# Gating layer and exit of FFN 0: where one conditioning sum and the first third's normalization are done

## The chip, the cores and the metric

The kernel runs on one core of a Trainium2 chip. A core has five engines that run beside each other and meet only at semaphores: TensorE (matrix products; PE in the profile), VectorE (DVE), ScalarE (ACT), GpSimd (POOL) and SyncE (SP), which here only issues DMAs. The metric is the device time of one execution in microseconds (us); less is better.

## The reference, cut to what matters

Two token streams go through two layers: 128 context tokens and 1024 latent tokens, held together as 1152 tokens of width 1024. Layer 0 mixes tokens with a gated MLP, layer 1 with latent attention; each layer is followed by a SwiGLU feed-forward (FFN). Ahead of each half-layer the tokens are RMS-normalized and modulated with a shift and a scale, and behind it the result is gated:

```python
mod = (jax.nn.silu(c) @ ada_w[i] + ada_b[i])          # 6 * 1024 numbers per stream
sh1, sc1, g1, sh2, sc2, g2 = jnp.split(mod, 6, axis=-1)
h = _modulate(_rms_norm(x, norm1_g[i]), sh1, sc1)      # h * (1 + scale) + shift
x = x + g1 * mixer(h)
h = _modulate(_rms_norm(x, norm2_g[i]), sh2, sc2)
x = x + g2 * ((silu(g) * u) @ f_w_out[i])              # g, u = split(h @ f_w_in[i])
```

Two places of this matter here: the conditioning product `silu(c) @ ada_w[1]` of layer 1, which the kernel computes beside the gating layer of layer 0, and the normalization at the start of layer 1, which stands between FFN 0 and the attention.

## The kernel before, in words

Everything is float32, and each matrix product is done in three passes: a weight or activation is split into a rounded high part (written by ScalarE) and the low rest (written by VectorE by subtraction), and TensorE multiplies high by high, high by low and low by high. Activations lie with the 1024 features as 8 chunks of 128 partitions and the 1152 tokens along the free axis, in three thirds of 384 tokens (`CH`). Each engine runs its own program, written out by hand; the order in it is fixed, and counters (`Count`) work out the semaphore values. A wait at the head of an engine's program holds all that is behind it.

**Gating layer.** Its second half is a loop of eight turns (`mixer_turn`, 58 to 61 us each). TensorE's order in a turn is: mix one gate tile (L1088), the matrix-vector sums of two conditioning tiles (`ada_group`, L905), an input product (`in_job`), mix the second gate tile, `ada_group` for one tile, `ada_group` for two tiles, another input product, `ada_group` for one tile, and 8 output products (`out_jobs`), one for each feature chunk. Two PSUM sets take turns, so an output product may start only when VectorE has read the one two before it. A conditioning tile is 128 columns of `ada_w`; for each, VectorE forms the product with the condition and sums over the 8 feature blocks in 16 instructions (`ada_sums`: 8 blocks by 2 streams, L2873 and L2876, 128x128 for one tile, 128x256 for a pair), and TensorE then only adds over partitions. VectorE's order in a turn is: the first gate tile (`mixed`: add a bias, multiply, scale the next tile, low part), the sum of one tile (from `tmp[:, 3]`), the sum of two tiles (from `adu`), the low part of a weight unit (`split`, L2416), the second gate tile, one tile, two tiles, a split, and 8 output reads (`out_tiles`, L2894) with a split after the fourth and the eighth. SyncE loads the weight units and conditioning tiles in the order of `Loads.mixer_turn`; a conditioning load waits until the sum before the last is done, a weight unit until the low part of the unit before is done.

**FFN.** The hidden features are computed for 22 tiles in two passes. The b pass handles the first third of the tokens, the a pass the second and last thirds together, with a seven-product form for a tile (`s_job`, L1115 to L1117) whose weights are partly sums that GpSimd forms (`weight_sums`, L3418). The a pass runs in turns of two tiles and 8 output products (L1233). So the first third of `x` is final before the a pass starts. The output weights of a turn go through one raw buffer, `oraw`: the second half is loaded by SyncE only when VectorE has split the first.

**Exit of FFN 0.** While TensorE does the last tile's `s_job`, ScalarE squares the first third (`early_square`) and GpSimd adds the squares (`early_sums`, L3356). Behind the tile TensorE forms the mean square (`mean_square`, L784), and then come the last output products, by thirds and by trios of chunks (`a_last_out_jobs`); VectorE reads a trio with `third_out` (L2465) and so frees its PSUM set. In between VectorE takes the reciprocal of the root (`third_rstd`, L2474), scales and gains each chunk of the first third (`third_lo`, L2488, two instructions a chunk for the two streams), and subtracts ScalarE's high part (L2497, two a chunk). The other two thirds follow; the last one has its scaling on GpSimd (L3365), its gain and shift on ScalarE (`last_third_norm`) and one subtraction a chunk on VectorE (L2507). TensorE's first products of the attention (`third_in_jobs`, L876) go third by third and wait for each chunk's low part; the first product behind them is an `in_job` (L759).

Of the kernel before, what the change touches and what calls it, by code (L numbers as in the profile page):

```python
# [129 lines left out]
def early_square_slot(k, n):  # L130

    return k.acc[:, third(0)] if n == 0 else chunk(k, 4 + (n - 1) % 4)
# [38 lines left out]
class Kernel:  # L171


    def __init__(self, nc, d, stack):
# [230 lines left out]
        self.y_stored = sem("y_stored")  # L405

# [96 lines left out]
class Loads(Engine):  # L503
# [34 lines left out]
    def program(self):  # L538
# [195 lines left out]
class Products(Engine):  # L734
# [118 lines left out]
    def third_in_jobs(self, early=True):  # L853
# [4 lines left out]
        for t in range(3):  # L858
# [21 lines left out]
            if early and t == 0:  # L880
                self.mean_square(2)
# [399 lines left out]
    def ffn(self, layer):  # L1281
# [255 lines left out]
class Activations(Engine):  # L1537
# [32 lines left out]
    def third_squares(self, t, trio, late=False):  # L1570
# [6 lines left out]
        for n in trio:  # L1577
            self.third_square(t, n)

    def early_square(self, n):  # L1580

        k = self.k
        if n == 0:
            self.eng.wait_ge(k.gl_made, self.GT.at())
# [4 lines left out]
    def third_square(self, t, n):  # L1589
# [4 lines left out]
        else:  # L1594
            a = 7 * t + n - 1
            dst = square_slot(k, a)
            if self.SU + a >= 6:
# [49 lines left out]
    def leave_ffn(self, shift):  # L1647

        k = self.k
        self.act(k.pre[:], k.eps[:], ACT.Sqrt)  # L1650
        self.third_root(0)
        self.third_norm(0, shift, 0, 2, k.hhi)
        self.third_squares(1, TRIOS[0], True)
        self.early_split(k.early[0])
        self.third_norm(0, shift, 2, 4, k.hhi)
        self.third_squares(1, TRIOS[1])
        self.early_split(k.early[1])
        self.third_norm(0, shift, 4, DT, k.hhi)
        self.third_squares(1, TRIOS[2])
# [125 lines left out]
    def a_tile(self, parity, kinds, squares=False):  # L1785
# [3 lines left out]
        for p in range(TILE_OPS):  # L1789
# [14 lines left out]
            if squares and p < 4:  # L1804
                self.early_square(2 * p)
                self.early_square(2 * p + 1)
# [12 lines left out]
    def a_turn(self):  # L1819
# [4 lines left out]
        self.a_tile(0, [op_kind(p + 13) for p in range(7)])  # L1824
# [8 lines left out]
    def a_pass(self):  # L1833
# [13 lines left out]
        with repeat(a, FT // 2 - 1, (J, 10), (self.Y, OPS_A), (self.YP, 12), (self.YJ, 2), (self.GT, 4),  # L1847
                    (self.WS, 10), (self.O2, 2), (self.BG2, 2)):
            self.a_turn()
        self.a_tile(1, [("tile", 1, 6)] + [("out", n // 2, n % 2) for n in range(4)] + [None, None], True)  # L1850
# [218 lines left out]
    def ffn(self, layer):  # L2069
        self.b_pass(layer * ADA + SH2)  # L2070
        advance(self, False)
        self.a_pass()
# [321 lines left out]
class Elementwise(Engine):  # L2394
# [147 lines left out]

    def leave_ffn(self, gate, shift):
# [11 lines left out]
        for trio in TRIOS:  # L2555
            self.third_out(gate, 2, trio)
# [109 lines left out]
    def a_tile(self, parity, kinds):  # L2666
# [4 lines left out]
        for p in range(TILE_OPS):  # L2671
            if p == 1:
                dve.wait_ge(k.m5_read, n.at(1))
# [60 lines left out]
    def a_pass(self, gate):  # L2734
# [8 lines left out]
        self.a_tile(1, [("tile", 1, 6)] + [("out", n // 2, n % 2) for n in range(4)] + [None, None])  # L2743
# [119 lines left out]
    def ada_sums(self, raw, n):  # L2863

        k, dve, v, slot = self.k, self.eng, self.nc.vector, self.V.odd()
        dve.wait_ge(k.ad_loaded[slot], self.loaded[slot].at(n) * 16)
        self.loaded[slot].step(n)
        for i in range(DT):
# [11 lines left out]
        r.then_inc(k.ad_summed, 1)  # L2880
        self.V.step()

    def out_tiles(self, gate, half):

        k, v = self.k, self.nc.vector
        for n in range(half * 4, half * 4 + 4):
# [9 lines left out]
            self.free(last)  # L2896

# [26 lines left out]
    def mixer(self):  # L2924
# [34 lines left out]
        self.split()  # L2959
        with repeat(dve, GT // 2 - 1, (J, 12), (T, 4), (self.U, 4), (self.A, 2), (self.L, 2 + 56),  # L2960
# [20 lines left out]
    def mixer_turn(self, i, last):  # L2981
        k, J = self.k, self.J
        self.mixed(i, 0, False, (ADA + 6 * i, 2))
        self.ada_sums(self.k.tmp[:, 3:4, 0:UNIT], 1)
# [13 lines left out]
        self.out_tiles(G1, 0)  # L2998
        self.split()
        self.out_tiles(G1, 1)  # L3000
        self.split()

    def ffn(self, layer):
# [3 lines left out]
        self.a_pass(gate)  # L3007
        if layer == 0:
            self.gains(1, V_N1, SC1)
# [326 lines left out]
class Moves(Engine):  # L3336
# [20 lines left out]

    def last_third(self):
# [62 lines left out]
    def ffn(self, layer):  # L3421
# [205 lines left out]
```

## Time and profile before

| | us |
|---|---|
| median of 3 runs | 3260.01 (3259.89 to 3261.77) |
| the profiled execution | 3256.86 |
| its span in the trace | 3255.3 |
| TensorE busy | 3105.9 (95%) |
| VectorE busy | 2300.8 (71%) |
| ScalarE busy | 1264.3 (39%) |
| GpSimd busy | 571.2 (18%) |

The profiled execution is 3.15 us below the median of the runs; 1.6 us of its own time lie outside its span. Times of events are given from the start of the span. The mean granted clock of TensorE was 0.977 of full speed.

### The profile page before, as it was taken

What the parts mean: (1) busy time and instruction counts of PE and PEld (TensorE: products, weight loads), DVE (VectorE), ACT (ScalarE), POOL (GpSimd) and SP (SyncE); (2) the same over time, 40 slices, a digit from 0 to 9 for tenths busy, and PEclk for the clock granted to TensorE, in tenths of its full rate; (3) what the DMA queues carried; (4) which work ended last, traced back from release to release, by engine and by line L of the source; (5) the groups of instructions that cost most, each with busy time, mean ns of one, the idle gap of its engine ahead of it and who ended that gap; (6) DMA issues with size and microseconds to landing.
All of it is one profiled execution on the core that took longest, in us unless ns stands there. A gap on an engine that the chain in (4) does not pass through costs nothing.

```text
span 3255.3 us, 51395 instructions
## 1 busy us (share of the span) xinstructions
PE 3105.9 (95%) x18145; PEld 3006.4 (92%) x18145; DVE 2300.8 (71%) x3938; ACT 1264.3 (39%) x2148; POOL 571.2 (18%) x509
## 2 busy tenths in 40 slices
PE   6999999998999999999899899999989999999997
PEld 4999999998999999999899788989889999999996
DVE  8755887888676777777756576666657777777674
ACT  4433111213444333333442474655735443333334
POOL 3100000000312222333310100000013213232232
PEclk8999999999999999999999999999999999999998
DMA  6444333331334322222113210101013332222221
GB/s 228 126 153 149 113 113 110 108 122 41 116 120 124 102 74 64 77 62 67 46 30 100 78 45 21 31 25 35 14 44 122 119 123 91 77 60 69 64 64 65
DMA packets 377566, 276.11 MB, mean 85 GB/s; under 512 B 19374, under 2 KB 338140, under 8 KB 377452
## 3 DMA queue, kind: packets, MB, share of 16 engines
q1 hardware_dynamic: 366508, 232.73, 23.4%
q0 software_dynamic: 10944, 41.85, 3.7%
q8 instruction: 73, 1.20, 0.2%
q14 instruction: 41, 0.34, 0.0%
HBM read 253.12 MB, written 21.40 MB: 84 GB/s over the span
## 4 chain that ended last, share of the span: by engine, by line
PE 74%; DVE 13%; issue 6%; ACT 3%; DMA 2%; SPq 1%; POOL 1%; DVEq 0%; ACTq 0%; POOLq 0%
PE set L759 19%; PE set L1115 11%; PE set L1116 11%; PE set L1117 11%; PE set L1233 10%; PE set L1395 3%; PE set L1407 3%; PE turned L974 2%; DVE pa L2876 2%; DMA oraw<-in_f_w_out 1%; DVE soft L3304 1%; DVE tmp L2488 1%; DVE x L2465 1%; PE set L876 1%; ACT pr L1539 1%
## 5 line engine op out<-in xcount | busy, mean ns | idle before, releaser
L3418 POOL TENSOR_TENSOR wsum<-graw 128x512 f32<-128x512 f32 x220 | 302.9, 1378 | 755.6 <-DVE sw L2662 651.5
L1115 PE MATMUL set<-hs,sw 128*128 128x384 f32 x1232 | 412.0, 334 | 3.7 <-DVE tmp L2679 3.5
L1117 PE MATMUL set<-hs,sw 128*128 128x384 f32 x1232 | 411.6, 334 | 0.0
L1116 PE MATMUL set<-hs,sw 128*128 128x384 f32 x1232 | 411.6, 334 | 0.0
L1539 ACT ACTIVATE whi<-wraw 128x512 fp32r<-128x512 f32 (+1 forms) x331 | 231.0, 713 | 457.7 <-PE set L1117 216.0
L1233 PE MATMUL set<-gah,sw 128*128 128x384 f32 x1280 | 283.5, 339 | 5.0 <-DVE tmp L2692 4.8
L2568 DVE TENSOR_TENSOR wlo<-wraw,whi 128x512 fp32r<-128x512 f32 x256 | 204.8, 816 | 109.2 <-ACT whi L1539 104.3
L1539 ACT ACTIVATE tmp<-set 128x384 f32<-128x384 f32 (+1 forms) x171 | 108.6, 635 | 364.2 <-PE set L759 251.8
L2717 DVE SCALAR_TENSOR_TENSOR x<-set,mod,x 128x768 f32<-128x768 f32 x160 | 162.6, 1016 | 106.8 <-PE set L1233 106.8
L1233 PEld LDWEIGHTS set<-gah,sw 128*128 128x128 f32 x1280 | 228.4, 188 | 9.0 <-DVE tmp L2692 8.7
L1115 PEld LDWEIGHTS set<-hs,sw 128*128 128x128 f32 x1232 | 231.2, 188 | 4.9 <-DVE tmp L2679 4.2
L1115 PE MATMUL set<-h0h,whi 128*128 128x384 f32 x672 | 227.9, 339 | 3.7 <-DVE x L2607 3.7
L1116 PEld LDWEIGHTS set<-hs,sw 128*128 128x128 f32 x1232 | 231.2, 188 | 0.0
L1117 PEld LDWEIGHTS set<-hs,sw 128*128 128x128 f32 x1232 | 231.2, 188 | 0.0
L1116 PE MATMUL set<-h0l,whi 128*128 128x384 f32 x672 | 228.2, 340 | 0.0
L1539 ACT ACTIVATE sw<-wsum 128x512 fp32r<-128x512 f32 x220 | 135.8, 626 | 237.4 <-PE set L1233 138.3
L1117 PE MATMUL set<-h0h,wlo 128*128 128x384 f32 x672 | 225.8, 336 | 0.0
L2662 DVE TENSOR_TENSOR sw<-wsum,sw 128x512 fp32r<-128x512 f32 x220 | 200.2, 911 | 19.3 <-ACT sw L1539 18.9
L759 PE MATMUL set<-hhi,whi 128*128 128x384 f32 x840 | 199.8, 346 | 2.1 <-ACT tmp L1539 2.1
L759 PE MATMUL set<-hlo,whi 128*128 128x384 f32 x840 | 195.5, 341 | 0.0
L759 PE MATMUL set<-hhi,wlo 128*128 128x384 f32 x840 | 195.5, 341 | 0.0
L2894 DVE SCALAR_TENSOR_TENSOR x<-set,mod,x 128x128 f32<-128x128 f32 (+2 forms) x240 | 133.0, 610 | 87.8 <-PE set L759 87.0
(292 smaller groups left out, 7343.5 us busy)
## 6 DMA issues: line engine op xcount, KB each, us to landing
wraw<-in_f_w_in SPq DMA_DIRECT2D x176, 256.0 KB, 3.0
graw<-in_f_w_in SPq DMA_DIRECT2D x176, 256.0 KB, 3.5
adu<-in_ada_w SPq DMA_DIRECT2D x48, 512.0 KB, 6.0
wraw<-in_f_w_out SPq DMA_DIRECT2D x88, 256.0 KB, 3.2
oraw<-in_f_w_out SPq DMA_DIRECT2D x88, 256.0 KB, 3.0
wraw<-in_a_w_in SPq DMA_DIRECT2D x64, 256.0 KB, 3.1
v_scratch<-vst POOLq DMA_DIRECT2D x16, 576.0 KB, 3.0
vld<-v_scratch POOLq DMA_DIRECT2D x16, 576.0 KB, 4.2
```

The costliest lines, as they stand in the source:

```text
L759: last = nc.tensor.matmul(ps[:, b, 0:cols], w, m[:, b * cols:(b + 1) * cols], start=(i == 0 and p == 0), stop=(i == n - 1 and p == 2))
L1115: mm(out, wh, mh, start=start, stop=False, skip_group_check=onto)
L1116: mm(out, wh, ml, start=False, stop=False, skip_group_check=onto)
L1117: return mm(out, wl, mh, start=False, stop=stop, skip_group_check=onto)
L1233: last = nc.tensor.matmul(ps[:, b, 0:CH], w, m[:, a, b, :], start=(a == 0 and p == 0), stop=(a == 1 and p == 2))
L1395: last = nc.tensor.matmul(ps[:, bank, 0:n], q[:, c], key[:, lo:lo + n], start=p == 0, stop=p == len(passes) - 1)
L1539: return self.nc.scalar.activation(out, in_, func, **kw)
L2568: self.nc.vector.tensor_tensor(lo, k.wraw[:, s, q * 512:(q + 1) * 512], hi, ALU.subtract).then_inc(k.bp_lo, 1)
L2662: self.nc.vector.tensor_tensor(k.sw[:, slot, 1, :], part_source(k, kind), k.sw[:, slot, 0, :], ALU.subtract).then_inc(k.wp_lo, 1)
L2717: self.free(self.nc.vector.scalar_tensor_tensor(dst, k.sets[self.J.odd()][:, 0:2, 0:CH], k.mod[:, gate + n, 1:2], dst, ALU.mult, ALU.add))
L2894: last = v.scalar_tensor_tensor(dst, src, k.mod[:, gate + n, c:c + 1], dst, ALU.mult, ALU.add)
L3418: g.tensor_tensor(k.wsum[:, (parity + j) % 2, :], a, b, op).then_inc(k.ws_made, 1)
```

## The change

In the gating layer the sum of the single tile that VectorE did between the two gate tiles is moved one turn ahead: it is cut in eight steps of two instructions, one behind each of the 8 output reads of the turn before. The first of them is done as a whole before the loop. SyncE loads that tile at the end of the turn before, not at the start of its own.

At the exit of FFN 0 the squares of the first third and their sums are done a tile earlier (beside the tile before the last; in FFN 1 as well), and the mean square is formed before the last tile. ScalarE takes the root and VectorE the reciprocal at the start of the last tile. GpSimd multiplies the 8 chunks by it (`first_third`), behind the last tile's weight sums; ScalarE applies gain and shift (two instructions a chunk), four chunks within the last tile and four behind it, and makes the high parts; VectorE is left with one subtraction a chunk (`first_third_lo`). The gains are formed before the last tile. The last output products begin when two of the four output weights are there, not all four. The mean square of the last third goes between the chunks of the first third's input products, and the reciprocal of the last third between the chunks of the second. The diff, cut:

```diff
-    return k.acc[:, third(0)] if n == 0 else chunk(k, 4 + (n - 1) % 4)
+    return k.acc[:, third(0)] if n == 0 else chunk(k, (n - 1) % 4)
+def normed_slot(k, n):
+    return chunk(k, (7, 8, 9, 10, 11, 6, 4, 5)[n])
...
 # SyncE, gating layer (the first of these ahead of the loop)
+        self.ada_job(1, 2)
...
         if not last:
             self.in_unit(w_in, (2 * i + 2) * P)
-        self.ada_job(1, 6 * i + 2)
         self.ada_job(2, 6 * i + 3)
...
             self.ada_job(2, 6 * i + 6)
+            self.ada_job(1, 6 * i + 8)
...
 # TensorE
-            if early and t == 0:
-                self.mean_square(2)
+                if early and t == 0 and n == 5:
+                    self.mean_square(2)
...
-        pe.wait_ge(k.wp_lo, self.Y.at(4))
+        pe.wait_ge(k.wp_lo, self.Y.at(2))
...
+                if n == 4:
+                    pe.wait_ge(k.wp_lo, self.Y.at(4))
...
-        self.s_job()
         if layer == 1:
             self.token_sums(0)
         else:
             self.mean_square(0)
+        self.s_job()
         self.a_last_out_jobs(layer == 1)
...
 # ScalarE, leave_ffn
+        self.eng.wait_ge(k.wp_lo, self.Y.at())
+        for n in range(7):
+            if n >= 4:
+                self.first_third(shift, n)
+            self.first_third_hi(n)
         self.act(k.pre[:], k.eps[:], ACT.Sqrt)
-        self.third_root(0)
-        self.third_norm(0, shift, 0, 2, k.hhi)
         self.third_squares(1, TRIOS[0], True)
+        self.first_third(shift, 7)
+        self.first_third_hi(7)
+        self.third_squares(1, TRIOS[1], True)
         self.early_split(k.early[0])
-        self.third_norm(0, shift, 2, 4, k.hhi)
-        self.third_squares(1, TRIOS[1])
+        self.third_squares(1, TRIOS[2], True)
         self.early_split(k.early[1])
-        self.third_norm(0, shift, 4, DT, k.hhi)
-        self.third_squares(1, TRIOS[2])
         for trio in TRIOS:
             self.third_squares(2, trio)
         self.third_root(1)
-        self.third_norm(1, shift, 0, DT, k.hhi)
+        self.third_norm(1, shift, 0, 4, k.hhi)
         self.third_root(2)
+        self.third_norm(1, shift, 4, DT, k.hhi)
...
 # ScalarE, a tile of the a pass
+            if shift is not None and p in (3, 4):
+                self.first_third(shift, 2 * p - 6)
+                self.first_third(shift, 2 * p - 5)
...
+    def first_third(self, shift, n):
+        k, h = self.k, normed_slot(self.k, n)
+        self.eng.wait_ge(k.xg_ready, self.XG + n + 1)
+        for p, q, c in third_parts(0):
+            r = self.act(h[:, p:q], h[:, p:q], ACT.Identity, scale=k.gain[:, n, c:c + 1],
+                         bias=k.mod[:, shift + n, c:c + 1])
+        r.then_inc(k.h3_made, 1)
+    def first_third_hi(self, n):
+        k = self.k
+        self.eng.wait_ge(k.h3_made, n + 1)
+        self.act(k.hhi[:, n, third(0)], normed_slot(k, n)).then_inc(k.hi3_ready, 1)
...
 # ScalarE, a_pass, before the last tile
+        self.a_turn(True)
+        if shift is not None:
+            self.act(k.pre[:], k.eps[:], ACT.Sqrt)
+            self.third_root(0)
...
 # VectorE, leave_ffn
+        self.first_third_lo(0, 3)
         self.third_out(gate, 1, TRIOS[0])
-        self.third_rstd(0)
-        self.third_lo(0, shift, 0, 3, k.hhi, k.hlo)
+        self.first_third_lo(3, 6)
         self.third_out(gate, 1, TRIOS[1])
+        self.first_third_lo(6, DT)
+        self.third_out(gate, 1, TRIOS[2])
         self.early_split(k.early[0])
-        self.third_lo(0, shift, 3, 5, k.hhi, k.hlo)
-        self.third_out(gate, 1, TRIOS[2])
         self.early_split(k.early[1])
-        self.third_lo(0, shift, 5, DT + 2, k.hhi, k.hlo)
...
         self.third_rstd(1)
-        self.third_lo(1, shift, 0, DT + 2, k.hhi, k.hlo)
+        self.third_lo(1, shift, 0, 6, k.hhi, k.hlo)
         self.third_rstd(2)
+        self.third_lo(1, shift, 6, DT + 2, k.hhi, k.hlo)
...
 # VectorE, last tile: at step 1, before the tile's first addition
+                if root:
+                    self.third_rstd(0)
...
 # VectorE, gating layer
-    def out_tiles(self, gate, half):
+    def out_tiles(self, gate, half, sums=False):
...
             self.free(last)
+            if sums:
+                self.ada_sums(k.tmp[:, 3:4, 0:UNIT], 1, n, n + 1)
...
         self.mixed(i, 0, False, (ADA + 6 * i, 2))
-        self.ada_sums(self.k.tmp[:, 3:4, 0:UNIT], 1)
         self.ada_sums(self.k.adu, 2)
...
 # GpSimd
+    def first_third(self):
+        k, g = self.k, self.eng
+        g.wait_ge(k.wp_lo, self.Y.at())
+        g.wait_ge(k.gl_made, 2 * FT - 2)
+        g.wait_ge(k.rc3_ready, self.RC + 1)
+        for n in range(DT):
+            g.tensor_tensor(normed_slot(k, n), k.x[:, n, third(0)], k.rstd[:, third(0)], ALU.mult
+                            ).then_inc(k.xg_ready, 1)
...
+        self.early_sums()
         self.weight_sums(1, TILE_OPS + 4)
+        if layer == 0:
+            self.first_third()
         Y.step(4)
-        self.early_sums()
```

## Rows read from the trace of the kernel before

**Rows 1.** What TensorE waited for, whole span: total us, times, longest us

```profile
PE set L1115 <- DVE x L2465: 24.9, 7, 6.3
...
PE turned L905 <- DVE pa L2876: 15.1, 9, 4.2
```

**Rows 2.** TensorE's timeline, gating layer: start us, us, line; idle before, releaser

```profile
407.83 1.05 PE L905 MATMUL turned<-ones,pa 128*128 128x1 f32 x8 [1.34 <-DVE pa L2876]
...
428.45 0.79 PE L759 MATMUL set<-ghi,whi 128*128 128x384 f32 x3 [0.25 <-DVE x L2894]
...
768.00 1.04 PE L905 MATMUL turned<-ones,pa 128*128 128x1 f32 x8 [1.19 <-DVE pa L2876]
```

**Rows 3.** VectorE's timeline, gating turn 1

```profile
397.94 3.76 DVE L2876 SCALAR_TENSOR_TENSOR pa<-tmp,cond,pa 128x128 f32<-128x128 f32 x14
...
402.15 5.62 DVE L2876 SCALAR_TENSOR_TENSOR pa<-adu,cond,pa 128x256 f32<-128x256 f32 x14
...
407.69 1.22 DVE L2416 TENSOR_TENSOR wlo<-wraw,whi 128x1024 fp32r<-128x1024 f32 x1
...
415.39 0.48 DVE L2873 TENSOR_SCALAR pa<-tmp,cond 128x128 f32<-128x128 f32 x2 [0.86 <-DMA tmp<-in_ada_w]
...
435.00 1.67 DVE L2894 SCALAR_TENSOR_TENSOR x<-set,mod,x 128x128 f32<-128x128 f32 x3 [1.45 <-PE set L759]
```

**Rows 4.** Timeline of ScalarE and of SyncE's DMA queue, gating turn 1

```profile
405.20 1.05 ACT L1539 ACTIVATE whi<-wraw 128x1024 fp32r<-128x1024 f32 x1
...
410.41 0.37 SPq L529 DMA_DIRECT2D tmp<-in_ada_w  x1
```

**Rows 5.** TensorE's timeline, exit of FFN 0

```profile
1593.96 0.81 PE L784 MATMUL turned<-acc,ones 128*128 128x384 f32 x2
...
1594.86 0.42 PE L1115 MATMUL set<-gah,sw 128*128 128x384 f32 x1
...
1624.91 0.69 PE L1115 MATMUL set<-gah,sw 128*128 128x384 f32 x1 [6.30 <-DVE x L2465]
...
1629.33 0.63 PE L876 MATMUL set<-hhi,early 128*128 128x384 f32 x1
...
1650.43 0.69 PE L876 MATMUL set<-hhi,early 128*128 128x384 f32 x1 [3.33 <-DVE hlo L2507]
...
1661.91 0.68 PE L759 MATMUL set<-hhi,whi 128*128 128x384 f32 x3
```

**Rows 6.** Windows view, stretch, us, busy us of each engine, granted clock (PEclk), DMA

```profile
1608.00:1629.00 21.00, 12.45 (x49) 11.84 (x50) 18.14 (x35) 10.88 (x25) 10.54 (x10) 0.76 0.17 50
```

**Rows 7.** VectorE's timeline, last tile and exit of FFN 0

```profile
1586.51 1.45 DVE L2662 TENSOR_TENSOR sw<-oraw,sw 128x512 fp32r<-128x512 f32 x1
...
1594.16 0.56 DVE L2692 TENSOR_TENSOR tmp<-tmp,set 128x384 f32<-128x384 f32 x1 [0.24 <-PE set L1117]
...
1601.55 2.54 DVE L2474 RECIPROCAL rstd<-rstd 128x384 f32<-128x384 f32 x1
...
1604.12 2.06 DVE L2488 SCALAR_TENSOR_TENSOR tmp<-x,gain,rstd 128x128 f32<-128x128 f32 x6
...
1634.37 1.68 DVE L2488 SCALAR_TENSOR_TENSOR tmp<-x,gain,rstd 128x384 f32<-128x384 f32 x3
```

**Rows 8.** ScalarE's timeline, last tile and exit of FFN 0

```profile
1590.68 0.63 ACT L1539 ACTIVATE sw<-oraw 128x512 fp32r<-128x512 f32 x1 [0.92 <-DMA oraw<-in_f_w_out]
...
1595.88 1.28 ACT L1539 ACT_TABLE_LOAD   x1
...
1604.90 1.49 ACT L1539 ACTIVATE hhi<-tmp,mod 128x128 fp32r<-128x128 f32 x4 [7.05 <-DVE tmp L2488]
```

**Rows 9.** GpSimd's timeline, last two tiles and exit of FFN 0

```profile
1566.52 1.29 POOL L3418 TENSOR_TENSOR wsum<-graw 128x512 f32<-128x512 f32 x1 [12.15 <-DVE sw L2662]
...
1583.81 9.30 POOL L3356 TENSOR_TENSOR acc<-acc,tmp 128x384 f32<-128x384 f32 x7 [9.28 <-ACT tmp L1539]
...
1646.10 8.99 POOL L3365 TENSOR_TENSOR tmp<-x,rstd 128x384 f32<-128x384 f32 x8 [12.27 <-DVE rstd L2474]
```

More of the change, by code:

```diff
@@ L405, in __init__ @@
         self.y_stored = sem("y_stored")
+        self.h3_made = sem("first_third_modulated")
 class Engine:
@@ L1577, in third_squares @@
         for n in trio:
-            self.third_square(t, n)
+            self.third_square(t, n, late)
     def early_square(self, n):
@@ L1596, in third_square @@
             dst = square_slot(k, a)
+            if lo_read and n < DT - 1:
+                self.eng.wait_ge(k.lo3_ready, self.HL + n)
             if self.SU + a >= 6:
@@ L1783, in w_hi, with a_tile @@
         self.Y.step()
-    def a_tile(self, parity, kinds, squares=False):
+    def a_tile(self, parity, kinds, squares=False, shift=None):
         k, a, J, YP, n = self.k, self.eng, self.J, self.YP, self.YJ
@@ L1803, in a_tile @@
                 self.w_hi(kinds[p])
-            if squares and p < 4:
-                self.early_square(2 * p)
-                self.early_square(2 * p + 1)
+            if squares and 1 <= p < 5:
+                self.early_square(2 * p - 2)
+                self.early_square(2 * p - 1)
+            if shift is not None and p in (3, 4):
+                self.first_third(shift, 2 * p - 6)
+                self.first_third(shift, 2 * p - 5)
         J.step()
@@ L1823, in a_turn @@
         self.a_hidden(1)
-        self.a_tile(0, [op_kind(p + 13) for p in range(7)])
+        self.a_tile(0, [op_kind(p + 13) for p in range(7)], squares)
         for half in range(2):
@@ L1831, in a_turn, with a_pass @@
         self.GT.step(4)
-    def a_pass(self):
+    def a_pass(self, shift):
         k, a, J = self.k, self.eng, self.J
@@ L1846, in a_pass @@
         self.GT.step(2)
-        with repeat(a, FT // 2 - 1, (J, 10), (self.Y, OPS_A), (self.YP, 12), (self.YJ, 2), (self.GT, 4),
+        with repeat(a, FT // 2 - 2, (J, 10), (self.Y, OPS_A), (self.YP, 12), (self.YJ, 2), (self.GT, 4),
                     (self.WS, 10), (self.O2, 2), (self.BG2, 2)):
             self.a_turn()
-        self.a_tile(1, [("tile", 1, 6)] + [("out", n // 2, n % 2) for n in range(4)] + [None, None], True)
+        self.a_turn(True)
+        if shift is not None:
+            self.act(k.pre[:], k.eps[:], ACT.Sqrt)
+            self.third_root(0)
+        a.wait_ge(k.sq3_used, self.SU + 7)
+        self.a_tile(1, [("tile", 1, 6)] + [("out", n // 2, n % 2) for n in range(4)] + [None, None],
+                    shift=shift)
         self.a_hidden(1)
@@ L2071, in ffn @@
         advance(self, False)
-        self.a_pass()
+        self.a_pass(ADA + SH1 if layer == 0 else None)
         if layer == 0:
@@ L2541, in enter_ffn, with first_third_lo @@
         self.third_lo(0, shift, 7, DT + 2, k.h0h, k.h0l)
+    def first_third_lo(self, lo, hi):
+        k = self.k
+        for n in range(lo, hi):
+            self.eng.wait_ge(k.hi3_ready, self.HL + n + 1)
+            self.nc.vector.tensor_tensor(k.hlo[:, n, third(0)], normed_slot(k, n), k.hhi[:, n, third(0)],
+                                         ALU.subtract).then_inc(k.lo3_ready, 1)
     def leave_ffn(self, gate, shift):
         k = self.k
+        self.first_third_lo(0, 3)
         self.third_out(gate, 1, TRIOS[0])
-        self.third_rstd(0)
-        self.third_lo(0, shift, 0, 3, k.hhi, k.hlo)
+        self.first_third_lo(3, 6)
         self.third_out(gate, 1, TRIOS[1])
+        self.first_third_lo(6, DT)
+        self.third_out(gate, 1, TRIOS[2])
         self.early_split(k.early[0])
-        self.third_lo(0, shift, 3, 5, k.hhi, k.hlo)
-        self.third_out(gate, 1, TRIOS[2])
         self.early_split(k.early[1])
-        self.third_lo(0, shift, 5, DT + 2, k.hhi, k.hlo)
-        for trio in TRIOS:
-            self.third_out(gate, 2, trio)
+        self.third_out(gate, 2, TRIOS[0])
+        self.third_out(gate, 2, TRIOS[1])
+        self.third_out(gate, 2, TRIOS[2])
         self.third_rstd(1)
-        self.third_lo(1, shift, 0, DT + 2, k.hhi, k.hlo)
+        self.third_lo(1, shift, 0, 6, k.hhi, k.hlo)
         self.third_rstd(2)
+        self.third_lo(1, shift, 6, DT + 2, k.hhi, k.hlo)
         self.last_third_lo()
@@ L2732, in a_turn, with a_pass @@
         self.a_hidden(0)
-    def a_pass(self, gate):
+    def a_pass(self, gate, leave):
         for p in range(1, 6):
@@ L2742, in a_pass @@
             self.a_turn(gate)
-        self.a_tile(1, [("tile", 1, 6)] + [("out", n // 2, n % 2) for n in range(4)] + [None, None])
+        if leave:
+            self.gains(1, V_N1, SC1)
+        self.a_tile(1, [("tile", 1, 6)] + [("out", n // 2, n % 2) for n in range(4)] + [None, None], leave)
         self.a_hidden(1)
@@ L2861, in ada, with ada_sums @@
         T.step()
-    def ada_sums(self, raw, n):
+    def ada_sums(self, raw, n, lo=0, hi=DT):
         k, dve, v, slot = self.k, self.eng, self.nc.vector, self.V.odd()
-        dve.wait_ge(k.ad_loaded[slot], self.loaded[slot].at(n) * 16)
-        self.loaded[slot].step(n)
-        for i in range(DT):
+        if lo == 0:
+            dve.wait_ge(k.ad_loaded[slot], self.loaded[slot].at(n) * 16)
+            self.loaded[slot].step(n)
+        for i in range(lo, hi):
             for c in range(2):
@@ L2879, in ada_sums @@
                     self.L.step()
-        r.then_inc(k.ad_summed, 1)
-        self.V.step()
-    def out_tiles(self, gate, half):
+        if hi == DT:
+            r.then_inc(k.ad_summed, 1)
+            self.V.step()
+    def out_tiles(self, gate, half, sums=False):
         k, v = self.k, self.nc.vector
@@ L3006, in ffn @@
         self.b_pass(gate)
-        self.a_pass(gate)
+        self.a_pass(gate, layer == 0)
         if layer == 0:
-            self.gains(1, V_N1, SC1)
             self.leave_ffn(gate, ADA + SH1)
```

13 lines of the change are left out of this document (7 added, 6 removed).

## The prediction

> **What bounds the kernel now.** I read the page's busy shares first: TensorE bounds almost every stage, so a change off TensorE can only win back time in which TensorE waits. The table of TensorE's waits names the two places that this change touches [rows 1]. One is VectorE's conditioning sums (L2876), 15.1 us in nine waits; the other is VectorE's reading of FFN results (L2465), 24.9 us in seven, about half of them at the exit of FFN 0, the rest at the two FFN entries.
>
> In the gating layer the timeline shows one wait of 1.34 us in each of turns 1 to 6, always before the sums of a pair behind the second mix, and one of 1.19 us in the last turn [rows 2]; the row of 1.34 stands for six alike. A second, smaller wait, for an output read, comes in some turns (0.25 us here). VectorE's rows show why: between the gate tiles it sums a single tile (397.94) and then a pair (402.15), which ends when TensorE has already been standing for 1.3 us [rows 3].
>
> At the exit, TensorE's first output product starts at 1594.86 and the first ordinary product of the attention at 1661.91, which is 67.05 us [rows 5]. From 1629.33 to 1650.43, without the wait of 3.33 us, it did 96 products and a mean square (0.90 us, from 1593.96 to 1594.86): (17.8 - 0.9) / 96 = 0.176 us a product. The stage holds 96 output products, 144 input products and two mean squares that stay, 16.9 + 25.3 + 1.8 = 44.0 us at that pace. So 23 us are lost there, to waits and to a clock that is down behind them: in 1608 to 1629 TensorE was busy 12.45 of 21 us at a mean granted clock of 0.76, between the levels 1.2 and 2.4 GHz, after waits of 4 to 6 us [rows 6].
>
> **Gating layer, term by term.** The single tile's 16 instructions take about 4.2 us of VectorE between the gate tiles, its 14 accumulating ones 3.76 [rows 3]. Taken out there, the pair is summed by about 403.7, and TensorE, which comes at 406.5, waits no more: 6 x 1.34 = 8.0 us.
>
> Is something else late next? The split of a weight unit (407.69) has stood behind the sums; now it waits for ScalarE's high part, which ends at 406.25 [rows 4], and runs 1.4 us earlier. SyncE's next loads are released by that split, so the conditioning tile issued at 410.41, for which VectorE waits at 415.39 [rows 3, 4], comes 1.4 us earlier too. VectorE's chain and TensorE's products thus shift by the same amount, and the small waits for output reads stay as they are. In the first turn nothing is gained: the long wait ahead of it is for a pair that doesn't move, and the single sum only changes places with the first gate tile. In the last turn VectorE is busy through to the output reads, and starts the second gate tile when ScalarE's mixed tile is there: about 1.1 us.
>
> Where the sum goes: VectorE idles 1.45 us behind most output reads [rows 3]. Two instructions at the spacing of the run (3.76 / 14 = 0.27 us) are 0.54 us; alone, without overlap, they could be some 0.7. Below nothing is excluded, above 1.45 it isn't covered. I take 0.55: hidden, also where a split takes 1.2 of that gap, since the next gaps catch up. What is queued behind the pair is the next read, and for that TensorE waits when the gap is used up. The tile's load has to wait for the sum of the tile before in the same buffer (about 418 to 419.5) and takes about 5 us (410.41 to 415.39, with two issues more): there at about 424.5, two microseconds before its first use. SyncE holds nothing else meanwhile, since its next unit waits for a later split anyway.
>
> Gating layer: 8.0 + 1.1 = 9.1 us gained.
>
> **Exit of FFN 0, term by term.** VectorE loses one reciprocal (2.54 us) and 32 narrow instructions for the first third (16 scalings at 2.06 / 6 = 0.34 us [rows 7], 16 subtractions I take alike), about 11 us, and gets 8 subtractions of about 0.55. GpSimd's early sums (7 in 9.30 us) move into a stretch where it sat idle for 12.15 us; the weight sums behind them come later, but the next weight is not needed before the last tile. Its eight multiplications cost as at 1646.10: 8.99 us [rows 9].
>
> The last tile gets longer. The mean square ahead of it costs 0.9 us. ScalarE then loads the root's table (1.28 [rows 8]) and takes the root, VectorE takes the reciprocal before its first output weight: instead of one step (some 2 us) before the second one at 1586.51 [rows 7], that weight is split at about 1588.7. The reload of `oraw` stands behind it: before, from the end of the second split (1587.96) to ScalarE's high part (1590.68 [rows 8]) 2.7 us. So ScalarE gets the third weight at 1591.4, then gains two chunks (0.37 us an instruction [rows 8], 1.5 us), the fourth weight at 1593.6, two more chunks until 1595.7, and only then the tile's last activation. VectorE's last read of the tile, which frees the PSUM set for the output products, ends at about 1597.4 and not at 1594.72 [rows 7]. TensorE's output products start at 1597.5: 2.6 us late. The bounds: 0.9 if ScalarE finds room for all of it, about 8 if each of VectorE's operations beside GpSimd grows as the weight split at 1586.51 did.
>
> A rule speaks against this edit. The Trainium skill, SBUF — State Buffer, section Who interferes with whom, says that a VectorE instruction with two SBUF inputs and a GpSimd instruction reading SBUF lock each other out for a whole instruction. The trace agrees in part: the split at 1586.51 beside GpSimd took 1.45 us, and others in the same stretch less.
>
> Behind the tile, TensorE does 44.0 us of work, and I expect these waits: 1.0 us for the second trio's read, since the first third's subtractions stand between the reads; 1.5 us ahead of the last trio of the last third. There ScalarE becomes the limit: from 1598.4 it has four high parts, three chunks, a table load, eight squares, one more chunk and two weight splits (1.05 each, as in [rows 4]) in a row, 14 us; VectorE's split and read follow. Then 1.3 us in the second third, where the reciprocal of the last third (2.5) now stands before chunk 4: 2.5 + 1.7 for three scalings [rows 7] and 1.2 a chunk against TensorE's 1.05 a chunk; and 1.0 for the pace of the last third's chunks. The wait of 3.33 us at 1650.43 goes, as that reciprocal comes earlier. End: 1597.5 + 44.0 + 4.8 = 1646.3 instead of 1661.91, 15.6 us less; I take off 0.6 for ScalarE's weight splits, which are now close behind. 15.0 us.
>
> The Trainium skill, ScalarE: Activation LUTs, section What ACT_TABLE_LOAD costs, gives 2.66 us for a switch of tables with its drain; the row has 1.28. By the page's figure the exit would gain 13.6, as one load stands in ScalarE's chain.
>
> **FFN 1** gets the earlier sums too. There the sums over tokens stood where TensorE waited for the set anyway; ahead of the tile they cost about 0.6 us.
>
> **Sum.** 9.1 + 15.0 - 0.6 = 23.5 us. Against the profiled execution's 3256.86 that is 3233.4; the median of the runs is 3.15 above it, so I forecast **3236.5 us**. A measurement of this kernel can't tell less than about 0.2% (6.5 us) from no change.
>
> **Rivals.**
>
> *The last tile takes back half of the exit.* ScalarE's gains stand before its weight parts, and VectorE's splits beside GpSimd lengthen; at the upper bound the output products start 8 us late and ScalarE's chain of 14 us moves with them by another 3: 3236.5 + 8 = 3244.5. For it: 1.45 us at 1586.51. Against: VectorE's operations that read PSUM kept their time there. By the Trainium skill's rule on that port (SBUF — State Buffer, Who interferes with whom) every split beside GpSimd would wait for up to a whole multiplication.
>
> *The load takes the place of the sum.* If the moved tile lands after its first use, or the tile waited for at 415.39 doesn't come earlier, VectorE is late for the output reads by what TensorE gained, and the gating layer gives nothing: 3245.6. For it: VectorE waits for that load already [rows 3]. Against: the load is released by the split that moves.
>
> *Slower: the pairs between the reads don't fit.* Eight reads of 1.6 us, eight pairs and two splits of 1.2 must fit in TensorE's 25.0 us (eight products of 3.12, the 1.67 and the 1.45 of [rows 3]). A pair of 1.22 us fills this; at 1.65 us seven turns lose 7 x 3.4 = 24 us and the whole gain is gone; at 2.0 it is about 3279. Against: a single tile's instructions ran at 0.27 us. For: never seen alone.
>
> **How the numbers follow.** Forecast 0.66, own range 3231 to 3242. Last tile 0.19, load 0.10, pairs 0.05 by these. The range to 0.8 takes in both middle rivals with 2 us beyond: 3229 to 3248. Faster by over 0.2%: nearly all of the first three, 0.89; within 0.2%, both middle rivals together, 0.06; slower 0.05.
>
> **What would show it.** Right: no wait for L2876 in turns 1 to 7 but the first; VectorE's pairs in the gaps of L2894, which stay spaced by 3.12; the first output product some 2.6 us behind the tile's end; ScalarE ahead of the wait before the last trio; the first `in_job` of the attention 24 to 25 us earlier. Wrong: new waits for L2894 or DMA in every turn; waits over 4 us in the exit; a granted clock still near 0.76 there.

## The result, and the profile after

The changed kernel takes **3238.69 us** (median; runs from 3232.45 to 3244.32), the one before 3260.01 us in the same comparison: ratio 0.993, 95% interval 0.9917 to 0.9943, some 21 us less. The forecast was 3236.5 us. The profiled execution has a span of 3237.1 us, 18.2 below the 3255.3 of before.

First TensorE's waits of the changed kernel over the whole span (total us, times, longest), to lay beside [rows 1]; L2504 is the old L2465, L2929 the old L2876, L2948 the old L2894.

```profile
PE set L1122 <- DVE x L2504: 14.3, 6, 6.0
...
PE set L883 <- DVE hlo L2536: 9.8, 4, 3.6
PE set L1240 <- DVE tmp L2742: 7.3, 11, 2.1
PE set L766 <- DVE x L2948: 6.6, 7, 1.7
...
PE turned L912 <- DVE pa L2929: 5.8, 2, 4.2
```

The waits for the sums fell from 15.1 to 5.8 us and those for FFN results from 24.9 to 14.3, as forecast. But the waits for the gating layer's output reads (L2948) are now 6.6 us, one in each of seven turns; before there were 2.2 in three of them.

Waits are not the whole time, however. The next table lists stages by rows of TensorE's timeline in both traces: the 4.20-us wait for a pair ahead of the first turn, the first product of FFN 0 (the row with the wait of 5.97), the first product of its last tile's output, the attention's first ordinary product, the first product of FFN 1, and the end of the span.

| stage | before, us | after, us | change | forecast |
|---|---|---|---|---|
| start to the pair's wait (330.60, 328.62) | 330.60 | 328.62 | -2.0 | 0 |
| gating turns and FFN 0's entry (to 808.60, 792.40) | 478.00 | 463.78 | **-14.2** | -9.1 |
| FFN 0 to the first output product (1594.86, 1585.38) | 786.26 | 792.98 | **+6.7** | +2.6 |
| exit (to 1661.91, 1640.42) | 67.05 | 55.04 | **-12.0** | -17.6 |
| attention (to 2413.56, 2394.04) | 751.65 | 753.62 | +2.0 | 0 |
| FFN 1 and output (to 3255.3, 3237.1) | 841.74 | 843.06 | +1.3 | +0.6 |

By the spans the gain is 18.2 us of the 23.5 forecast, and it didn't come by the forecast's terms: the gating layer gave 5 us more than they said, and the two stages from FFN 0 to the attention 9.7 us less (5.3 and not 15.0).

**Gating layer.** TensorE in whole turns, in the windows view: stretch, length, busy us of each engine, granted clock, DMA share, GB/s. First the kernel before, turns 2, 3, 5 and 6 (turn 1 has 1.00, turn 4 has 0.97):

```profile
466.00:526.00 60.00, 58.38 (x348) 58.30 (x348) 49.45 (x106) 11.25 (x11) 1.07 (x3) 0.97 0.35 107
526.00:585.00 59.00, 57.09 (x348) 56.68 (x348) 48.45 (x104) 10.50 (x10) 0.68 (x2) 1.00 0.36 109
...
645.00:706.00 61.00, 59.95 (x348) 59.86 (x348) 49.07 (x105) 10.77 (x11) 0.77 (x3) 0.94 0.35 105
706.00:768.00 62.00, 59.94 (x348) 59.89 (x349) 50.31 (x108) 11.81 (x12) 0.38 (x1) 0.94 0.34 103
```

and turn 5 of before in pieces of 3 us, TensorE alone:

```profile
643.00:646.00 3.00, 1.66 (x17) 1.00 0.07 18
646.00:649.00 3.00, 3.00 (x12) 0.50 0.79 246
649.00:652.00 3.00, 3.00 (x11) 0.50 0.88 238
652.00:655.00 3.00, 3.00 (x17) 0.86 1.13 336
```

The second line begins right behind the wait of 1.34 us, which ends at 645.59: 12 products in 3 us where 19 are usual, at 0.50 of the clock, the lower of its two levels. Behind these waits TensorE thus paid a second price, which the prediction didn't see. After the change every turn looks like this, in the same view as the first table, and TensorE's timeline has one wait in a turn (shown is turn 1's):

```profile
578.00:636.00 58.00, 57.18 (x353) 56.86 (x352) 48.97 (x104) 11.33 (x11) 1.06 (x2) 1.00 0.37 111
```

```profile
426.61 0.79 PE L766 MATMUL set<-ghi,whi 128*128 128x384 f32 x3 [0.95 <-DVE x L2948]
```

The same wait stood in the kernel before, but only where the clock stayed up: 0.25 us in turn 1 [rows 2] and 1.21 in turn 3, none in turns 2, 4, 5 and 6, where TensorE came later by its half-speed stretch:

```profile
547.80 0.79 PE L759 MATMUL set<-ghi,whi 128*128 128x384 f32 x3 [1.21 <-DVE x L2894]
```

**Last tile and exit.** TensorE's timeline of the changed kernel, to lay beside [rows 5]; the two lines of L883 wait for low parts of the second third:

```profile
1585.38 0.41 PE L1122 MATMUL set<-gah,sw 128*128 128x384 f32 x1 [3.56 <-DVE tmp L2742]
...
1604.62 0.44 PE L1122 MATMUL set<-gah,sw 128*128 128x384 f32 x1 [1.31 <-DVE x L2504]
...
1613.86 0.88 PE L791 MATMUL turned<-acc,ones 128*128 128x384 f32 x2 [0.99 <-POOL acc L3400]
...
1622.96 0.44 PE L883 MATMUL set<-hhi,early 128*128 128x384 f32 x1 [1.97 <-DVE hlo L2536]
1625.51 0.69 PE L883 MATMUL set<-hhi,early 128*128 128x384 f32 x1 [0.91 <-DVE hlo L2536]
...
1640.42 0.68 PE L766 MATMUL set<-hhi,whi 128*128 128x384 f32 x3
```

The waits of 6.30 and 3.33 us of before [rows 5] are gone, and with them this one of 4.52:

```profile
1608.57 0.66 PE L1115 MATMUL set<-gah,sw 128*128 128x384 f32 x1 [4.52 <-DVE x L2465]
```

The windows view of TensorE shows the clock of the changed kernel behind the waits of 3.56 and 1.97 us:

```profile
1585.00:1591.00 6.00, 5.62 (x23) 0.72 0.46 126
1621.00:1631.00 10.00, 7.13 (x24) 0.66 0.00 0
1585.00:1640.00 55.00, 48.56 (x242) 0.91 0.16 44
```

At the lower level, half of the upper one, 0.91 over 55 us means some 10 us spent there and 55 x 0.09 = 5 us lost: with 44.0 us of products and 6.05 us of waits (0.17, 0.70 and those above but the first) this makes the stage's 55.

### The profile page after: what moved, and what is told of

The parts are those of the page before. It is cut to its first block, busy times and chain, and to the rows that moved or that the text cites. A ratio compares the mean times of both kernels' runs of the same rounds, so it can differ in the third digit from the quotient of the medians.

```text
span 3237.1 us, 51344 instructions
## 1 busy us (share of the span) xinstructions
PE 3093.6 (96%) x18145; PEld 2992.4 (92%) x18145; DVE 2292.1 (71%) x3914; ACT 1271.3 (39%) x2159; POOL 582.0 (18%) x517
## 4 chain that ended last, share of the span: by engine, by line
PE 70%; DVE 13%; issue 7%; DMA 4%; ACT 4%; SPq 1%; POOL 1%; DVEq 0%; ACTq 0%; POOLq 0%
PE set L766 19%; PE set L1122 10%; PE set L1240 10%; PE set L1123 9%; PE set L1124 9%; PE set L1404 3%; PE set L1416 3%; DMA oraw<-in_f_w_out 2%; PE turned L981 2%; DVE pa L2929 1%; DMA tmp<-in_ada_w 1%; DVE sw L2710 1%; PE set L883 1%; DVE soft L3359 1%; SPq L643 1%
## 5 line engine op out<-in xcount | busy, mean ns | idle before, releaser
L1240 PE MATMUL set<-gah,sw 128*128 128x384 f32 x1280 | 285.1, 340 | 7.7 <-DVE tmp L2742 7.3
L1240 PEld LDWEIGHTS set<-gah,sw 128*128 128x128 f32 x1280 | 228.2, 188 | 13.4 <-DVE tmp L2742 13.4
L2948 DVE SCALAR_TENSOR_TENSOR x<-set,mod,x 128x128 f32<-128x128 f32 (+2 forms) x240 | 133.2, 611 | 60.7 <-PE set L766 59.9
```

Of the source, the lines that this page charges most:

```text
L1240: last = nc.tensor.matmul(ps[:, b, 0:CH], w, m[:, a, b, :], start=(a == 0 and p == 0), stop=(a == 1 and p == 2))
L2948: last = v.scalar_tensor_tensor(dst, src, k.mod[:, gate + n, c:c + 1], dst, ALU.mult, ALU.add)
```

## The experiments

Eight kernels, in two groups of four, each group on one chip with its own runs of the kernel before (medians 3256.24 and 3258.22 us). Ratios are against those runs.

### Each half by itself

`e_gate` is the kernel before with the gating layer's hunks alone, `e_exit` the changed kernel with the same hunks undone:

```diff
 # SyncE's mixer_turn, VectorE's mixer_turn and out_tiles: e_gate has the lines with +, e_exit those with -
-        self.ada_job(1, 6 * i + 2)
...
+            self.ada_job(1, 6 * i + 8)
...
-        self.ada_sums(self.k.tmp[:, 3:4, 0:UNIT], 1)
...
-        self.out_tiles(G1, 0)
+        self.out_tiles(G1, 0, True)
```

> The kernel before with the gating layer's part alone (single conditioning tile summed in pairs between the output reads, its loads moved). Theory of the prediction's terms: 9.1 us less than before, six waits of 1.34 us gone and little else. Theory of the clock: 13 to 15 us less, because the granted clock no longer falls to half behind those waits (the profile of before has 0.94 to 0.97 in four of the seven turns, the changed kernel 1.00 in all); the turns are then 57.7 us apart and every one keeps a wait of 0.7 to 1.0 us ahead of the third output product.

> The changed kernel with the gating layer's part undone, so the exit of FFN 0 (and the order of sums in FFN 1) alone. By the prediction's terms 14.4 us less than before. By the rival that the last tile and the clock take back about half: 5 to 8 us less, the output products starting 3.5 us behind the tile's last product and the granted clock at half for 3 us behind that wait and for some 7 us in the second third.

Measured: `e_gate` 3243.2 us, ratio 0.9963 (0.9949 to 0.9977), 13.0 us less by the medians; `e_exit` 3251.74 us, 0.9983 (0.9971 to 0.9995), 4.5 us less. Forecast were 9.1 and 14.4. The interval of `e_exit`, 1.6 to 9.4 us, leaves its forecast out; that of `e_gate`, 7.5 to 16.6 us, takes in both readings, 9.1 and 13 to 15, and only the trace tells more: the gating stage of `e_gate` took 798.53 - 332.17 = 466.36 us, 11.6 less than before, with the clock at 1.00 in all seven turns, and its third output products wait 0.39 to 1.87 us. `e_exit` keeps the old gating layer, so it is a second trace of that; windows view, TensorE alone:

```profile
405.00:462.00 57.00, 55.62 (x333) 0.97 0.37 113
462.00:520.00 58.00, 56.28 (x345) 1.00 0.36 111
520.00:578.00 58.00, 55.34 (x340) 1.00 0.36 111
578.00:636.00 58.00, 56.66 (x340) 0.97 0.35 106
636.00:693.00 57.00, 54.90 (x338) 1.00 0.34 100
693.00:751.00 58.00, 56.66 (x340) 0.97 0.34 108
```

The same wait of 1.34 us stands in each of its six turns, and the clock falls behind those of turns 1, 4 and 6 (in the first trace 2, 4, 5 and 6). So the second price stands in both traces, but which waits pay it changes. The waits for output reads are again in the other turns alone: 0.38, 1.31 and 0.76 us in turns 2, 3 and 5. Of the exit's forecast gain about a third is left.

### The load behind the new waits

`e_load` issues the single tile's load ahead of SyncE's wait for the weight unit:

```diff
         self.out_unit(w_out, 2 * P * i, 1)
+        self.ada_job(1, 6 * i + 5)
         if last:
...
             self.in_unit(w_in, (2 * i + 3) * P)
-        self.ada_job(1, 6 * i + 5)
```

> The changed kernel with the load of the single tile that is summed after the second mix issued ahead of SyncE's wait for the weight unit, not behind it. If the waits ahead of the third output product (6.6 us in seven turns) come from VectorE waiting for this load (1.5 us in each turn), they go and the time falls by 4 to 6 us against the changed kernel; if the pairs between the reads cause them, they stay and the time with them.

Measured: 3232.94 us, ratio 0.9923 (0.991 to 0.9936). All seven waits for L2948 are gone. In the total the interval overlaps that of the changed kernel (0.9917 to 0.9943), so the rest is read from the trace. SyncE's queue and VectorE in one turn of `e_load`:

```profile
394.37 0.38 SPq L535 DMA_DIRECT2D tmp<-in_ada_w  x1
```

```profile
412.69 1.36 DVE L2966 TENSOR_TENSOR glo<-tmp,ghi 128x1152 fp32r<-128x1152 f32 x1
413.96 0.48 DVE L2926 TENSOR_SCALAR pa<-tmp,cond 128x128 f32<-128x128 f32 x2
```

and the same sum in the changed kernel:

```profile
410.67 1.36 DVE L2966 TENSOR_TENSOR glo<-tmp,ghi 128x1152 fp32r<-128x1152 f32 x1
413.55 0.48 DVE L2926 TENSOR_SCALAR pa<-tmp,cond 128x128 f32<-128x128 f32 x2 [1.53 <-DMA tmp<-in_ada_w]
```

There VectorE stands 1.53 us for a load issued at 407.85, then runs without a gap until the first output read ends at 426.56, just before TensorE's late product at 426.61. With the load there in time the gap is gone, and the gating stage takes 787.83 - 332.17 = 455.66 us, 8.1 less than in the trace of the changed kernel: 6.6 us are these waits, 1.6 a later one for L2504 (2.84 to 1.27). The pairs between the reads caused none of the waits.

### What makes the last tile late

`e_tile` moves ScalarE's scaling of the first four chunks out of the tile; `e_nrecip` shortens VectorE's reciprocal in it to 8 columns.

```diff
 # e_tile, ScalarE's a_tile
-            if shift is not None and p in (3, 4):
-                self.first_third(shift, 2 * p - 6)
-                self.first_third(shift, 2 * p - 5)
 # e_nrecip, VectorE's a_tile
                 if root:
-                    self.third_rstd(0)
+                    self.third_rstd(0, 8)
```

> The changed kernel with ScalarE's scaling of the first four chunks of the first third put behind the last tile instead of between its weight parts. If these scalings (3.7 us) make the tile late, the wait of 3.56 us ahead of the output products falls below 1 us. What follows in time: if ScalarE's queue behind the tile is the limit, the later waits grow by as much and the total moves by less than 1 us; if not, 3 to 5 us less, with the half-speed stretch behind the wait gone too.

> The changed kernel with the reciprocal of the first third taken of 8 columns and not 384, which leaves out nearly all of that work; the normalisation of that third is then not the reference's. If the reciprocal in the last tile (2.55 us ahead of the first output weight's split) makes the tile late by way of the reload behind the second split, the wait of 3.56 us falls to about 1 us and the exit ends 2.5 to 4 us earlier; if the scalings do, the wait stays above 2.5 us.

`r_after`, the changed kernel itself, ran beside them:

> The changed kernel once more, beside the kernels of this group on one chip, and for a second trace. If the extra small waits in FFN 0 for the reload of the output weights' raw buffer (0.2 to 0.5 us in four turns) and the half-speed stretches move from one execution to the next, the turns and amounts differ from the first trace; if the change makes them, they stand in the same turns.

Measured: `r_after` 3241.13 us, ratio 0.9945 (0.9928 to 0.9963); `e_tile` 3240.23, 0.9947 (0.9926 to 0.9967); `e_nrecip` 3234.31, 0.9923 (0.9902 to 0.9944). TensorE's first output product in the three, one line from each:

```profile
1589.64 0.42 PE L1122 MATMUL set<-gah,sw 128*128 128x384 f32 x1 [4.12 <-DVE tmp L2742]
```

```profile
1586.21 0.66 PE L1122 MATMUL set<-gah,sw 128*128 128x384 f32 x1 [3.15 <-DVE tmp L2738]
```

```profile
1587.40 0.42 PE L1122 MATMUL set<-gah,sw 128*128 128x384 f32 x1 [1.78 <-DVE tmp L2743]
```

With the scalings moved the wait shrinks by 0.4 to 1.0 us (3.15 against 3.56 and 4.12), and the stage behind it, where ScalarE now has all eight chunks to scale, grows from 54.94 to 1644.39 - 1586.21 = 58.18 us. With the reciprocal cut from 2.55 to 0.20 us the wait falls by 2.34 us, to 1.78, and the clock stays at 1.00 behind it (in `r_after` 0.72 over 6 us). So the reciprocal is the main cause, by way of the reload. In the changed kernel VectorE, SyncE's queue and ScalarE show the chain:

```profile
1572.20 2.55 DVE L2513 RECIPROCAL rstd<-rstd 128x384 f32<-128x384 f32 x1
...
1575.07 1.41 DVE L2710 TENSOR_TENSOR sw<-oraw,sw 128x512 fp32r<-128x512 f32 x1
```

```profile
1576.51 1.75 SPq L650 DMA_DIRECT2D oraw<-in_f_w_out  x2
```

```profile
1579.10 0.63 ACT L1548 ACTIVATE sw<-oraw 128x512 fp32r<-128x512 f32 x1 [3.00 <-DMA oraw<-in_f_w_out]
```

The reciprocal holds up the split that frees the first half of `oraw`; it ends at 1576.48, the reload is issued at 1576.51, and ScalarE stands 3.00 us for it (0.80 in `e_nrecip`). As to total time, the intervals of `e_nrecip` and `r_after` overlap; the medians are 6.8 us apart.

The two traces of the changed kernel also answer for FFN 0's tiles. The waits of FFN 0's tiles for this same step (L1240 for L2742) are 3.7 us in six in the first trace, 3.2 in four in `r_after`, and 4.2 in six in `e_gate`, whose FFN 0 is that of before; the trace of before had 2.0 in two. They move from one execution to the next, so the stage's +6.7 us is not all the change's: it takes 788.33 us in `e_gate`, 2.1 more than before with the same FFN 0. From the first product of the last turn's outputs to the exit's first output product it is 35.86 us against 32.36 before: 3.5 us are (4.05 in `r_after`).

### GpSimd beside the second third

`e_hold` lets GpSimd begin the last third's multiplications only when VectorE has done the second third's low parts:

```diff
         g.wait_ge(k.rc3_ready, self.RC + 3)
+        if hold:
+            g.wait_ge(k.lo3_ready, self.HL + 16)
```

> The changed kernel with GpSimd's multiplications of the last third held until VectorE has finished the low parts of the second third. If GpSimd slows VectorE there (1.25 and 1.35 us for instructions that take 0.6 us alone), these return to 0.6 us, the two waits of 1.97 and 0.91 us in the second third shrink, the clock stays up, and the exit ends 2 to 4 us earlier. If the reciprocal of the last third ahead of them is the cause, the wait of 1.97 us stays, and the last third starts late: the same or 1 to 2 us more.

Measured: 3239.61 us, ratio 0.9952 (0.9939 to 0.9965). VectorE's timeline in the changed kernel, where GpSimd multiplies from 1621.28 on:

```profile
1621.11 0.52 DVE L2527 SCALAR_TENSOR_TENSOR tmp<-x,gain,rstd 128x384 f32<-128x384 f32 x1
1621.55 1.35 DVE L2536 SCALAR_TENSOR_TENSOR hlo<-tmp,mod,hhi 128x384 fp32r<-128x384 f32 x1
1622.94 1.25 DVE L2527 SCALAR_TENSOR_TENSOR tmp<-x,gain,rstd 128x384 f32<-128x384 f32 x1
1624.11 3.16 DVE L2536 SCALAR_TENSOR_TENSOR hlo<-tmp,mod,hhi 128x384 fp32r<-128x384 f32 x3
```

and in `e_hold`, where GpSimd begins at 1624.60:

```profile
1621.17 0.52 DVE L2527 SCALAR_TENSOR_TENSOR tmp<-x,gain,rstd 128x384 f32<-128x384 f32 x1
1621.61 0.61 DVE L2536 SCALAR_TENSOR_TENSOR hlo<-tmp,mod,hhi 128x384 fp32r<-128x384 f32 x1
1622.25 0.62 DVE L2527 SCALAR_TENSOR_TENSOR tmp<-x,gain,rstd 128x384 f32<-128x384 f32 x1
1622.79 1.67 DVE L2536 SCALAR_TENSOR_TENSOR hlo<-tmp,mod,hhi 128x384 fp32r<-128x384 f32 x3
```

0.61 against 1.35 us: beside GpSimd such an instruction takes about twice as long. The Trainium skill (SBUF — State Buffer, Who interferes with whom) says that VectorE with two inputs in SBUF and GpSimd reading SBUF shut each other out; these rows agree. The waits of 1.97 and 0.91 become one of 1.23, and the clock in 1621 to 1631 is 0.99 and not 0.66. Yet the exit takes 54.72 us and not 55.04: the last third now starts late, TensorE waits 1.11, 0.48 and 0.34 us for it, and the clock falls there instead, to 0.63 in 1630 to 1633 and 0.80 in 1633 to 1636. Of the wait of 1.97 us, 1.23 thus belong to the reciprocal ahead of it and the rest to GpSimd. Both readings were half right, and holding GpSimd back pays for what it saves.

### A version with the causes mended

`e_best` has the earlier load, the reciprocal behind the second output weight's split, the first four chunks scaled by VectorE behind the tile, and VectorE's second split of the attention's weights one read later:

```diff
 # on top of e_load; VectorE's a_tile and leave_ffn (ScalarE's four scalings go)
+            if p == 3 and root:
+                self.third_rstd(0)
...
+        for n in range(4):
+            h = normed_slot(k, n)
...
+                r = v.tensor_scalar(h[:, p:q], h[:, p:q], k.gain[:, n, c:c + 1],
+                                    k.mod[:, shift + n, c:c + 1], ALU.mult, ALU.add)
...
-        self.early_split(k.early[1])
         self.third_out(gate, 2, TRIOS[0])
+        self.early_split(k.early[1])
```

> Three mends in one: the load issued earlier as in the run before; in the last tile the reciprocal behind the second output weight's split, and the first four chunks scaled by VectorE behind the tile; VectorE's second split of the attention's weights behind the first read of the last third. By the load alone 4 to 8 us less than the changed kernel. If the last tile's lateness is then gone and not given back, another 3 to 5 us less; if ScalarE's queue or GpSimd behind the tile gives it back, no more than the load brings.

Measured: **3225.38 us**, ratio 0.9894 (0.9878 to 0.9911), 15.8 us below `r_after` on the same chip and 32.8 below the kernel before. Its timeline at the first output product, and TensorE's windows:

```profile
1571.16 0.41 PE L1123 MATMUL set<-gah,sw 128*128 128x384 f32 x1 [0.75 <-DVE tmp L2751]
```

```profile
1571.00:1577.00 6.00, 5.84 (x33) 1.00 0.15 43
1609.00:1619.00 10.00, 6.81 (x29) 0.83 0.00 0
```

The tile is no longer late and no half-speed stretch follows it. Part of it comes back: a wait of 3.02 us for the first read at 1580.74, and the exit takes 1627.66 - 1571.16 = 56.5 us. In this trace the gating stage gives 8.4 us against the changed kernel's and the stage to FFN 0's first output product 5.6, of which the tile's wait is 2.8; the rest is FFN 0's changing waits. The second third's waits (1.97, 1.24) stand as they were.

## Why the prediction came out right, and where it was wrong

**Pair waits, right for six turns.** Six waits of 1.34 and one of 1.19 us went: 9.1 forecast, 9.3 by the table of waits. In the last turn, though, the time came back at TensorE's next wait, for the gate tile's low part (0.72 us before, 2.01 after). Its stretch up to FFN 0's entry is still 1.3 us shorter (42.29 and 41.03 us, from 766.31 and 751.37 on); what differs there beside the waits is the clock, 0.93 over 768 to 809 before and 1.00 and 0.97 over 751 to 772 and 772 to 792 after. So the term of 1.1 us came out in size, but not by the wait.

**"The small waits for output reads stay as they are", right for a turn, wrong for the sum.** They grew by 4.4 us, though VectorE's chain and TensorE's products did "shift by the same amount", roughly. Counted from the first product of the second mix (403.98 and 462.66 before, 402.97 and 460.85 after), the load that VectorE waits for is there 11.41 us later in turn 1 and 12.35 in turn 2 before, 10.58 and 10.48 after: 0.8 and 1.9 us earlier, where TensorE gained 1.34. What failed is the count of turns. In two traces with the old gating layer, five of the turns 1 to 6 stayed at full clock and have a wait of 0.25 to 1.31 us, and the seven in which the clock fell have none; in three with the new one all these turns are at full clock, with waits of 0.39 to 1.34 us. The half-speed stretches had hidden this wait. `e_load` shows that it is the load that sets it, but the rival of the load, by which the load would not come earlier, did not come true. That the pair of sums is hidden between the reads was right.

**The price of a wait, undersized.** The turns lost 8.0 us of waits, gained 4.4, and are yet 12.96 us shorter from the first turn to the last (from the pair's wait to the first conditioning product behind the second mix of the last turn, 766.31 before and 751.37 after: 435.71 to 422.75). That is 9.3 us more than the waits. The clock of before accounts for it: turns 2 and 4 give 60 x 0.03 each, turns 5 and 6 61 x 0.06 and 62 x 0.06, together 11 us, with about 1 us of doubt from the rounding. The row to look at was the granted clock of each turn; the prediction read the clock only at the exit. That the clock is the cause was not tried by itself: what the runs show is that all traces with the new gating have 1.00 in these turns and both with the old one have not.

**Last tile 2.6 us late, nearly right in place, short in size.** It is 3.5 us late (4.05 in `r_after`), mainly by the reload behind the reciprocal, as the working said; ScalarE's scalings, which it also charged, cost 0.4 to 1.0 us there (`e_tile`).

**Exit 48.8 us (and 0.6 taken off), undersized.** The waits came to 6.05 us and not 4.8. The second trio's is 0.70 (forecast 1.0), the last trio's 1.31 (1.5), the second third's 2.88 (1.3), and the last third's pace cost nothing (1.0); 0.99 for GpSimd's sums ahead of a mean square was not on the list. The second third was off because VectorE's instructions there were charged at their price without GpSimd beside them. The stage also lost 5 us by the lower clock, behind waits that the prediction had itself listed, while it took all products at 0.176 us. The table load, a doubt raised with the Trainium skill (ScalarE: Activation LUTs, What ACT_TABLE_LOAD costs: 2.66 us with its drain), took 1.28 us in each of its three rows (1568.62, 1574.17, 1592.35), as before, with no more than 0.02 us between it and the instruction ahead; a drain doesn't show, and the measurement decides.

**FFN 1 + 0.6, right.** The first output product there waits 0.74 us against 0.18 before. The rest of the +1.3, and the attention's +2.0, is not explained by the change: `e_hold` and `e_gate` take 750.32 and 748.43 us from the attention's first product to FFN 1, and `e_exit` 753.89.

So the forecast's 9 us came out as 13.0 by the medians of `e_gate`, and its 15 us as 4.5 by those of `e_exit`. In the traces the gating stage takes 463.8 to 466.5 us with the new order (the six traces without the earlier load) and 475.8 and 478.0 with the old, 9.3 to 14.2 less; FFN 0 and its exit take 847.9 to 849.6 us with the new order (the changed kernel twice and `e_exit`) and 853.3 and 855.6 with the old, 3.7 to 7.7 less. The clock is more than the whole of the first error and about half of the second (5 us of 9.7), with opposite signs: where the waits went it gave time back, where waits stayed it took some. The forecast of the total was right partly by this cancelling, and partly by luck of the measured executions: it added 3.15 us because the profiled execution of before lay that far below its median, while that of the changed kernel is its median. By the spans it misses by 5.3 us, by the medians by 2.2.

## What to carry to other kernels

Price a wait of TensorE by the windows behind it and not by its length alone: read the granted clock turn by turn before summing waits. When a wait is removed, look for the next late input with its own release time; a load whose buffer is already free should not stand behind another load's wait in the queue. An instruction put into a chain that frees a buffer delays, by its length, whatever waits for the reload; here 2.55 us was moved behind the split by a few lines.

## What the hardware showed that was not expected

The clock fell to 0.50 behind some waits of 1.34 us (four of six in one trace, three of six in another) and stayed at 1.00 behind the others, and behind all waits of 0.4 to 1.9 us for the output reads of the new gating. At the exit 1.78 us (`e_nrecip`), 3.02 (`e_best`) and 3.49 (`e_exit`) left it at 1.00, while it fell behind 2.17 us (`e_exit`), 3.15 (`e_tile`), 3.56 and 4.12. So the length of a wait alone doesn't decide; what does stays open. The waits of 1.34 us stand among the one-column products of L905, the others between products of 384 columns.

Beside GpSimd's multiplications VectorE's two-input instructions took about twice as long (0.61 to 1.35 us), and the multiplications were lengthened in turn: 1.26 us each (3.77 for three) against 0.99 for one of that size at 1583.55 in the same trace.
